# Hybrid encoder block: transposes by a scaled identity, another order on VectorE and in the router, permuted rows, and fp32 gathers

**Profiler page.** The page is one execution under the profiler, slowest core; times in us unless marked ns, Lnnn a source line. Parts: engine busy times, 40 slices in busy tenths (PEclk is TensorE's granted clock), DMA queues, the critical chain, the costliest instruction groups (busy, mean ns, idle before and its releaser), DMA issues.

```text
span 1176.2 us, 13972 instructions
## 1 busy us (share of the span) xinstructions
PE 1064.3 (90%) x5773; PEld 514.8 (44%) x5773; DVE 344.3 (29%) x667; ACT 196.3 (17%) x295; POOL 28.4 (2%) x26
## 2 busy tenths in 40 slices
PE   6989979999999999899889888988899889988987
PEld 5767879863333333333333333333333333333332
DVE  6789655641212121212121111211112112211211
ACT  4544633440001001000100010001000100000001
POOL 2200001110000000000000000000000000000000
PEclk9999989989999999999999999999999999999999
DMA  9332576758999999999999999999999999999995
GB/s 279 110 120 73 178 215 223 307 227 369 431 437 430 429 429 428 429 437 431 430 429 429 428 435 433 431 429 429 428 430 436 431 430 429 429 428 436 432 419 235
DMA packets 45322, 435.74 MB, mean 370 GB/s; under 512 B 4946, under 2 KB 23467, under 8 KB 28077
## 3 DMA queue, kind: packets, MB, share of 16 engines
q1 hardware_dynamic: 44632, 433.69, 88.7%
q10 hardware_dynamic: 662, 1.65, 0.5%
HBM read 433.69 MB, written 1.05 MB: 370 GB/s over the span
## 4 chain that ended last, share of the span: by engine, by line
PE 57%; DMA 30%; DVE 7%; ACT 3%; issue 1%; SPq 0%; DVEq 0%; ACTq 0%
DMA ring<-in_expert_w 30%; PE ps L988 24%; PE ps L1043 12%; PE ps L1065 5%; ACT shared L1423 2%; PE ps L658 1%; PE ps L660 1%; PE ps L659 1%; PE ps L964 1%; PE ps L1009 1%; DVE slot_parts L451 1%; DMA ring<-in_w_in 1%; PE ps L935 1%; PE ps L864 1%; PE ps L974 1%
## 5 line engine op out<-in xcount | busy, mean ns | idle before, releaser
L988 PE MATMUL ps<-ring,shared 128*64 128x512 f32 x2048 | 452.7, 597 | 30.8 <-DMA ring<-in_expert_w 30.5
L988 PEld LDWEIGHTS ps<-ring,shared 128*64 128x64 f32 x2048 | 148.1, 138 | 315.7 <-issue 263.9
L1043 PE MATMUL ps<-ring,shared 128*64 128x512 f32 x1024 | 228.7, 599 | 11.2 <-ACT shared L1423 11.0
L1433 ACT ACTIVATE shared<-shared 128x512 f32<-128x512 f32 x31 | 19.6, 633 | 706.7 <-DVE shared L1850 706.7
L1043 PEld LDWEIGHTS ps<-ring,shared 128*64 128x64 f32 x1024 | 71.4, 137 | 149.0 <-issue 133.2
L1850 DVE TENSOR_SCALAR shared<-ps 128x512 f32<-128x512 f32 x31 | 21.4, 692 | 386.1 <-PE ps L988 386.1
L1863 DVE COPY shared<-ps 64x512 f32<-64x512 f32 x31 | 21.2, 683 | 326.4 <-PE ps L1043 326.4
L658 PE MATMUL ps<-u_parts,slot_parts 128*128 128x256 f32 x224 | 65.7, 294 | 9.5 <-DVE mixer_rests L1714 5.4
L451 DVE TENSOR_TENSOR slot_parts<-ring,slot_parts 128x2048 fp32r<-128x2048 f32 x24 | 55.4, 2307 | 44.0 <-ACT slot_parts L1211 44.0
L659 PE MATMUL ps<-slot_parts 128*128 128x256 f32 x224 | 64.7, 289 | 0.0
L660 PE MATMUL ps<-u_parts,slot_parts 128*128 128x256 f32 x224 | 64.7, 289 | 0.0
(11 more groups left out here) (275 smaller groups left out, 802.9 us busy)
## 6 DMA issues: line engine op xcount, KB each, us to landing
ring<-in_expert_w SPq DMA_DIRECT2D x61, 4096.0 KB, 28.2
ring<-in_expert_w SPq DMA_DIRECT2D x67, 2048.0 KB, 30.2
ring<-in_w_in SPq DMA_DIRECT2D x17, 1024.0 KB, 6.6
ring<-in_expert_w SPq DMA_DIRECT2D x6, 1024.0 KB, 31.2
ring<-in_w_out SPq DMA_DIRECT2D x4, 1024.0 KB, 8.8
ring<-in_w_hyena_up SPq DMA_DIRECT2D x2, 1024.0 KB, 6.3
ring<-in_w_attn_up SPq DMA_DIRECT2D x4, 512.0 KB, 13.0
xh<-in_x SPq DMA_DIRECT2D x2, 512.0 KB, 3.7
```

The lines of the kernel that those rows point to most:

```text
L988: mm = pe.matmul(hid[h * 64:(h + 1) * 64, b, :], cols[:, k, :], w[:, c * 512:(c + 1) * 512], start=False, stop=(k == 7), skip_group_check= ...
L1043: mm = pe.matmul(ybk[h * 64:(h + 1) * 64, :], lhs, w[:, kk, wd * 512:(wd + 1) * 512], start=False, stop=(f == 7), skip_group_check=True)
```

**Timings so far.**

| what | value |
|---|---|
| time, median of 3 runs (lowest, highest) | 1187.77 us (1180.69, 1188.88) |
| profiled execution: its own time, its span | 1178.06 us, 1176.2 us |
| TensorE busy | 1064.3 us, 90% |
| VectorE, ScalarE, GpSimd busy | 344.3, 196.3, 28.4 us |
| read from HBM | 433.69 MB, 370 GB/s over the span |
| chain that ended last | TensorE 57%, DMA 30%, VectorE 7%, ScalarE 3% |

**Task.**

```
u = RMSNorm(x) * norm1_g
proj = u @ w_in        # Hyena v,x1,x2 | q,k,v | two gates
y_hy = Hyena(...)      # short conv, then two long convolutions by FFT, filters from a small sine MLP
y_at = GQA attention with per-head RMSNorm and rotary positions
h = x + (sigmoid(g_hy) * (y_hy @ w_hyena_up) + sigmoid(g_at) * (y_at @ w_attn_up)) @ w_out
hn = RMSNorm(h) * norm2_g
logits = hn @ router_w + router_b          # top 4 of 32 experts, softmax over the four
out = h + sum over experts e of gate_e * (swiglu(hn[tokens of e] @ w1[e] + b1[e]) @ w2[e] + b2[e])
```

**Change tried.** The transposes of x become fp32 matmuls against an identity scaled by 1/rms, and the gain is applied by ScalarE and VectorE as they take the result out of PSUM. The filter's first arguments, the matmuls that turn the norm row, the second filter product, part of the router and one copy of h into PSUM change places. GpSimd writes hn in permuted order, so that a gather reads adjacent columns, and all gathers use fp32 hn and an fp32 selection. The three bf16 parts and the instructions that made them are gone.

```diff
 GROUPS = (
-    [f"uT{i}" for i in range(4)] + ["vec", "fv", "f1"] + ["z0", "z1", "f2", "z2", "z3"]
+    ["g1", "fv", "f1"] + [f"uT{i}" for i in range(4)] + ["vec"] + ["z0", "z1", "f2", "z2", "z3"]
     + [f"h{t}{c}" for t in range(2) for c in range(4)] + ["row0", "row1"]
     + ["q0", "q1", "kv0", "kv1"]
-    + ["nrm0", "nrm1", "cn"] + [f"kf0{r}{f}" for f in (1, 0) for r in range(2)]
+    + ["nrm0", "nrm1", "kf001", "kf011", "cn", "kf000", "kf010"]
     + [f"z{i}" for i in range(4, 8)]
     + [f"kf1{r}{f}" for f in (1, 0) for r in range(2)]
...
-        g1b = ringw(4, 0, 1024)
-        u = ringw(6, 0, 2048).rearrange("p (t n) -> p t n", t=2)
+        squares = ringw(6, 0, 2048).rearrange("p (t n) -> p t n", t=2)
+        scaled_eye = ringw(5, 0, 256).rearrange("p (t n) -> p t n", t=2)
+        g1row = ringw(5, 256, P, KD)
         spec = ringw(6, 0, 2048).rearrange("p (r f n) -> p r f n", r=2, f=2)
...
-            sp.dma_start(g1b, norm1_g.partition_broadcast(P)).then_inc(in_name["g1b"], 16)
...
+            pe.wait_ge(in_name["g1"], 16)
+            end(pe.transpose(begin("g1")[:, 0:KD], g1row, ident[0:KD, 0:KD]), "g1")
+            pe.wait_ge(in_name["fvec"], 64)
+            bk = begin("fv")
+            end(pe.transpose(bk[0:FHID, 0:4], frow, ident[0:4, 0:4]), "fv")
+            pe.wait_ge(in_name["feats"], 16)
+            pe.wait_ge(in_name["fw1"], 16)
+            bk = begin("f1")
+            end(pe.matmul(bk[0:FHID, 0:T], fw1, feats, start=True, stop=True), "f1")
             for t in range(2):
                 pe.wait_ge(u_ready, t + 1)
                 for i in range(4):
                     bk = begin(f"uT{i}")
                     for k in range(2):
-                        mm = pe.transpose(bk[:, (2 * k + t) * P:(2 * k + t + 1) * P],
-                                          u[:, t, (2 * i + k) * P:(2 * i + k + 1) * P], ident)
+                        mm = pe.matmul(bk[:, (2 * k + t) * P:(2 * k + t + 1) * P], xh[:, t, (2 * i + k) * P:(2 * i + k + 1) * P],
+                                       scaled_eye[:, t, :], start=True, stop=True, skip_group_check=True)
                     if t == 1:
                         end(mm, f"uT{i}")
 
             pe.wait_ge(in_name["rows"], 48)
             bk = begin("vec")
             end(pe.transpose(bk[:, 0:56], rows, ident[0:56, 0:56]), "vec")
-            pe.wait_ge(in_name["fvec"], 64)
...
 
             def filter_spectrum(o):
                 for f in (1, 0):
+                    if o == 0 and f == 0:
+                        pe.wait_ge(nrow_ready, 1)
+                        bk = begin("cn")
+                        for j in range(8):
+                            mm = pe.matmul(bk[:, j:j + 1], nrow[:, j * P:(j + 1) * P], ones[0:1, 0:1], start=True, stop=True)
+                        end(mm, "cn")
                     for r in range(2):
                         g = f"kf{o}{r}{f}"
                         bk = begin(g)
...
                 end(mm, g)
+
+            def router(t, half):
+
+                wait_drained(pe, f"th{t}{half}")
+                for k in range(4 * half, 4 * half + 4):
+                    mm = pe.matmul(ps[:, BANK["lg"], t * NE:(t + 1) * NE], hnT[:, k, t * P:(t + 1) * P], rw[:, k, :],
+                                   start=(k == 0), stop=(k == 7))
+                return mm
...
+                            if t == 1 and h == 0:
+                                pe.wait_ge(rw_ready, 1)
+                                begin("lg")
+                                router(0, 0)
                 if i < 3:
                     mm.then_inc(out_used, 1)
...
             start_from_h(0, 0)
             start_from_h(0, 1)
-            start_from_h(1, 0)
 
...
                     for t in range(2):
-                        for a in range(3):
-                            first_col = kk // W1_ROWS * W1_ROWS * P + kk % W1_ROWS
-                            mm = pe.matmul(bank[:, k * P:(k + 1) * P], parts[:, a, t, first_col:first_col + W1_ROWS * (P - 1) + 1:W1_ROWS],
-                                           sel[:, t, :], start=(t == 0 and a == 0), stop=(t == 1 and a == 2))
-                mm.then_inc(t_full, 1)
-
-            def gather_first(half, bank=tbk):
-
-                for k in range(4):
-                    kk = 4 * half + k
-                    for t in range(2):
-                        first_col = kk // W1_ROWS * W1_ROWS * P + kk % W1_ROWS
-                        mm = pe.matmul(bank[:, k * P:(k + 1) * P], hn[:, t, first_col:first_col + W1_ROWS * (P - 1) + 1:W1_ROWS],
-                                       selF[:, t, :], start=(t == 0), stop=(t == 1))
+                        mm = pe.matmul(bank[:, k * P:(k + 1) * P], hn[:, t, kk * P:(kk + 1) * P],
+                                       sel[:, t, :], start=(t == 0), stop=(t == 1))
                 mm.then_inc(t_full, 1)
 
...
             pe.wait_ge(sel_ready, 1)
-            gather_first(0)
+            gather(0, 0, 1, 1)
             wait_drained(pe, "rk")
-            gather_first(1, ybk)
+            gather(0, 1, 1, 1, ybk)
 
             def overflow_places():
 
...
                     pe.wait_ge(loads_of(4)[0], 16)
 
             products_of_hidden(0, wait_first_chunk, 2, xg[:, 0, :, 0:SLOTS], after={1: overflow_places, 3: overflow_lists})
+            start_from_h(1, 0)
             start_from_h(1, 1).then_inc(comb, 1)
             pe.wait_ge(pad_rows, 2)
             pe.wait_ge(b2_placed, 192)
...
                 use = it * 10 + (3, 6, 8, 10)[j]
                 if j == 0:
                     turn_gates(use, it * 2 + 1)
-                    for t in range(2):
-                        pe.wait_ge(lo_ready[t], 1)
                     gather(1, 0, use + 1, it * 2 + 2)
...
 
+            act.dma_start(g1row, norm1_g[0].rearrange("(c p) -> c p", p=P)).then_inc(in_name["g1"], 16)
+            act.dma_start(feats, c_tab[0:FEMB, C_FEAT:C_COLS]).then_inc(in_name["feats"], 16)
+            act.dma_start(fw1, filt_w1[0]).then_inc(in_name["fw1"], 16)
             act.wait_ge(dve_step, 2)
             act.activation(mark[:, 4:5], mark[:, 5:6], ACT.Sqrt)
 
-            for t in range(2):
+            for t in range(TT):
                 act.wait_ge(in_x[t], 16)
-                act.activation(u[:, t, :], xh[:, t, :], ACT.Square, accum_out=stat[:, t:t + 1]).then_inc(x_ss, 1)
-            act.wait_ge(x_var, 1)
-            act.activation(stat[:, 4:6], stat[:, 2:4], ACT.Sqrt).then_inc(x_std, 1)
+                act.activation(squares[:, t, :], xh[:, t, :], ACT.Square, accum_out=stat[:, t:t + 1]).then_inc(x_ss, 1)
+                act.wait_ge(x_var, t + 1)
+                act.activation(stat[:, 4 + t:5 + t], stat[:, 2 + t:3 + t], ACT.Sqrt).then_inc(x_std, 1)
             def round_unit(n):
 
...
             for i in range(4):
                 wait_filled(act, f"uT{i}")
-                act.copy(uhi[:, 2 * i:2 * i + 2, :].rearrange("p k t -> p (k t)"), ps[:, BANK[f"uT{i}"], :]).then_inc(uhi_ready, 1)
+                if i == 0:
+                    wait_drained(act, "g1")
+                for k in range(2):
+                    act.activation(uhi[:, 2 * i + k, :], ps[:, BANK[f"uT{i}"], k * T:(k + 1) * T], ACT.Copy,
+                                   scale=g1k[:, 2 * i + k:2 * i + k + 1]).then_inc(uhi_ready, 1)
 
             act.copy(tile_of(unit_parts(0)[0], 1), tile_of(unit_raw(0), 1)).then_inc(unit_hi, 1)
             act.dma_start(fw3[0:FHID, :], filt_w3[0]).then_inc(in_name["fw3"], 16)
...
                     take_probs(j + 2)
+            act.wait_ge(spec_ready, 5)
             open_gate([f"ga{i}" for i in range(4)], gat, UNIT["ga2"], UNIT["hu1"])
             for i in range(4):
                 wait_drained(act, f"ib{i}")
...
 
-            def first_part(t):
-                act.wait_ge(hn_ready, 4)
-                act.copy(parts[:, 0, t, :], hn[:, t, :]).then_inc(hi_ready, 1)
-
-            def second_part(t):
-                act.wait_ge(res_ready[t], 1)
-                act.copy(parts[:, 1, t, :], resid[t]).then_inc(mid16_ready, 1)
-
             act.wait_ge(h_rstd, 1)
             for t in range(2):
                 for w in range(2):
                     act.wait_ge(hg_ready, 2 * t + w + 1)
                     part = hn[:, t, w * 512:(w + 1) * 512]
                     act.activation(part, part, ACT.Copy, scale=stat[:, 56 + t:57 + t]).then_inc(hn_ready, 1)
-            first_part(0)
-
             wait_drained(act, "lg")
             act.activation(gate[:], gate[:], ACT.Exp).then_inc(r_exp, 1)
-            first_part(1)
-
             def take_turn(dst, count, bank=7):
 
...
 
-            v.wait_ge(x_ss, 2)
-            v.tensor_scalar(stat[:, 2:4], stat[:, 0:2], 1.0 / D, EPS, ALU.mult, ALU.add).then_inc(x_var, 1)
-            v.wait_ge(x_std, 1)
-            link(v.reciprocal(stat[:, 6:8], stat[:, 4:6]))
-            v.wait_ge(in_name["g1b"], 16)
-            for t in range(2):
```

(118 more changed lines are left out.)

**Effect.** Run time stayed within half a per cent, down by 0.44%.

The changed kernel takes 1176.96 us (median of 18 runs, 1175.85 to 1178.03), the kernel before 1181.82 us (median of 18 runs on the same chips, 1176.89 to 1190.54). The ratio is 0.9956, 95% interval 0.9935 to 0.9978: 0.4% less. The spread is as telling as the median. Of the 18 runs of before, 8 lie at 1186.88 to 1190.54 us and 10 at 1176.9 to 1182.9; all 18 runs after lie within 2.2 us. The profiled executions, 1178.06 and 1176.35 us with spans of 1176.2 and 1174.2, are both from the lower end. The lower ten of before have a median of 1179.0 us, 2.0 above the changed kernel; the rest of the 4.9 us between the medians comes from the upper eight.

What follows compares the result with a forecast made beforehand. Expert weights streaming at 430 GB/s were taken as the bound, startable earlier only through the chain before the first gather's end. Savings summed to 12 us, added gather time being absorbed, giving 1176 us, range 1164 to 1186.

Steps and rivals of the forecast that it cites:

- the start: Kernel start: broadcast gain and a 2.5 us VectorE pass go, transposes wait for small transfers; 1.5 us saved.
- The norm row's matmuls: Moving the norm's matmuls: gains nothing, because VectorE sets that stretch.
- The bank drained before the second filter product: TensorE idle 5.9 us between 140 and 180; draining the first attention gate's bank first saves about 5 us.
- Router and copies of h: Before the first gather: one of three PSUM copies leaves the rank matmuls' way, router moves forward; 1.5 us saved.
- The first gather: Fp32 gather ahead of the expert loop: adjacent columns cut 241 ns to about 115 ns an instruction; 4.0 us saved.
- The strongest rival: Gathers: 241 ns belong to fp32 with 128 moving columns, not stride; about 1215 us; slower overall given 0.08.
- The later gathers: 30 gathers in the loop: each from 1.54 to about 1.85 us, 9 us added, absorbed by waiting for DMA.
- The premise: Expert weights stream at full DMA share from about 260 us; only time saved before the first gather's end counts.

**Why the prediction came out as it did.**

The prediction was 1176 us, from 1187.8, with a gain of 12 us in sum. The time is 1177.0, in the range, but the gain is 4.9 us in the medians and 2.0 us between two traces with the clock up over the filter taps. The kernel before turned out at 1181.8 us over 18 runs, two of its first three having been from the upper of two groups of executions. The size of the gain was wrong, by more than half, and that the time came out within 1 us of the forecast is luck: the forecast was counted down from a median that was 6 us too high, and its gains were 9 us too many.

The measured gain has two parts. The changed kernel gains 3.1 us ahead of the first expert product, by a faster first gather, a shorter wait behind the second filter product and a faster way through the router, less a start that is 6.4 us worse and 2.0 us lost at the filter spectra. And it has none of the executions that are some 9 us longer in the kernel before, those in which a wait of 1.3 us ahead of the filter taps is followed by 17 us at half the clock.

- **The failed step: the start.** It was priced as a gain of 1.5 us, with the waits for small transfers as a mere deduction. It is a loss of 6.4 us: the first projection matmul starts at 21.53 instead of 15.12. Three things make it. The transposes of x stand behind the filter's transposes, which wait until 10.31 for a transfer of 0.2 KB, and so begin 1.9 us later. As fp32 matmuls against a scaled identity they are 32 instructions in 6.42 us, where the transposes before were 16 in 3.59; the prediction put this at nothing. And the rest of the first weight tile comes behind eight rests of u on VectorE: moving that one instruction back brought the first projection to 17.21, of which 3.5 us are its own and 0.85 a small transfer that landed sooner. The transposes, later and longer, are left with 2.9 of the 6.4 us. The prediction looked at what VectorE no longer does (2.5 us) and not at which instruction TensorE's first real matmul waits for.
- **The norm row's matmuls** were priced at nothing. The stretch behind them, from the even spectra of the first filter to the second filter, got 2.0 us longer (15.5 against 13.5 us). With the old order put back alone it still took 15.1 us. Of the 2.0 us, 1.8 are the four matmuls of the first even spectra, which took 3.75 us at a clock of 0.50 and 1.96 in the kernel before, where the clock had been down earlier and was back. So the order itself costs about 0.4 us by one trace of each, and the rest is where the low clock happens to lie.
- **The bank drained before the second filter product** was priced at 5 us and gave 4.2 (a delay of 7.5 us at the second filter's spectra is 3.3 us at the Hyena up-projection). No run put this back alone; the figure is read between the two traces.
- **Router and copies of h** were priced at 1.5 us and gave 2.5. The copies ran at half clock before (six instructions in 5.28 us) and at full clock after (four in 1.80 us), so that an estimated 1.7 us, for the four that are left, is the clock. This is no accident of one execution: all three profiled kernels with the old order of the router took 5.28 us for the six, and all five with the new one 1.80 us for the four.
- **The first gather**: priced at 4.0 us, measured 3.9 (7.71 to 3.81 us, 241 to 119 ns an instruction). The strongest rival, that 241 ns belong to fp32 with 128 moving columns, is refuted by the same comparison: type and shape are the same, only the stride of the stationary columns went. With the gather part alone put into the kernel before, the first gather took 3.81 us as well. The Trainium skill, "SBUF — State Buffer", section "Door 1: The DMA port swizzle", says that SBUF is read in lines of 16 bytes and that each access which goes on to a new line costs extra. Four fp32 words apart is one word a line, and the trace agrees: twice the time. The same note counts a stride of 4 for fp32 as still free; here it was not, and the measurement decides.
- **The later gathers** were priced at 1.85 us each and take 2.07 (1.54 before). The added 16 us over thirty of them, not 9, were absorbed for the most part by waits, though by the waits for weights only to one half: those fell by 7.9 us, and those for VectorE ahead of the gate transposes from 12.1 to 7.9 us. From the first product to the last copy of the result the loop took 1.4 us longer (919.0 against 917.6).
- **The premise held**: what is gained ahead of the first expert product reaches the end nearly one for one. Over eight profiled executions the first product moved from 245.2 to 260.2 us, and the time from it to the last copy of the result stayed at 917.6 to 921.0 us.

The sum by the traces: +6.4 at the start, 0.9 of it made up before the spectra, +2.0 at the spectra, −4.2, −2.5 and −3.9: 3.1 us early at the first product, 1.8 at the last copy, 2.0 at the end.

**The cause that the prediction did not have** is what most of the measured 4.9 us is made of: 2.9 of them, as the lower group of the kernel before lies only 2.0 us above the changed kernel. The kernel before has two groups of executions, at 1177 to 1183 and at 1186 to 1192 us: 29 of its 64 runs are in the upper, and one, at 1184.9, is in neither. TensorE waits 1.3 us for the filter's second sine ahead of the filter taps; when the clock falls there to 0.50 (1.2 GHz), it stays down through the taps and into the q projection, 17 us in one trace and about 20 us in two others, with TensorE busy all along, and that costs 6 to 10 us. Sixteen unused matmuls in the gap took the whole upper group away: 1180.8 us with no run above 1182.0, where 8 of 15 runs of the kernel before on the same chip were above 1186. In the changed kernel the late start does the same by accident. TensorE begins its projections 6 us later, the sine is ready when they end, there is no wait, and all 18 runs are at 1176 to 1178. Making the start better by one moved instruction brought the wait back (1.8 us), and all 10 runs took 1183.9 to 1187.5 us. With the old start and the gap filled, the kernel took 1174.2 us. That is 2.8 us better than the change (4.1 us at the last copy of the result, between two traces), which is what the new start costs once the clock is held up. The low clock itself was read in traces of three kernels with the wait, one of them the kernel before with nothing but its gathers changed. No execution of the kernel before itself from its upper group was profiled, so for it the cause rests on that trace, on the filled gap, and on its mean clock, in 46 of its runs 0.975 to 0.983 in those above 1185 us and 0.982 to 0.990 in those below. Why the clock falls behind the same wait in some executions and not in others stays open. The Trainium skill, "TensorE: Matmul & The Clock Gate", section "HAM oscillation — how this bites in real kernels", warns that idle gaps between matmuls bring the clock down. These traces agree, but with shorter gaps than that section's example has: here 1.3 us was enough in about half of the executions.

**What to carry to other kernels.**

When the times of a kernel fall into two groups, read the granted clock in windows of a few microseconds ahead of asking what a change removes: a short wait of TensorE in front of long fp32 matmuls can cost several times its length (1.3 us of it cost some 9 us here), and a change that seems to gain or lose may only close or open that gap. When a matmul by a scaled identity is to take the place of a transpose, count its instructions: in fp32 it had two where the transpose had one, and 6.42 us where the transposes took 3.59. When a start is reordered, follow the instruction that the first large matmul waits for, through every engine's order, since small transfers and one subtraction set it here. Where a stationary fp32 operand is read with a stride of four words, permute it once where it is written, if an engine off the chain writes it anyway.

**What the runs showed of the hardware.**

- A fallen clock stayed at 0.50 for 17 to 20 us of back-to-back work. TensorE ran the filter taps in that time (fp32, 65 rows) and the first part of the q projection, in which it came back to 1.00. In the projections themselves it was back sooner: 0.50 from 21 to 27 us in the changed kernel, and from 24 to 27 us in the kernel before with its gap filled.
- The clock also fell without a wait: in the kernel before it went from 1.00 (236 to 238 us) to 0.50 (240 to 244 us) with TensorE busy throughout, on the router's matmuls with 32 moving columns.
- fp32 matmuls of 128x128 by 128: 119 ns an instruction (two per matmul) with adjacent stationary columns, 241 ns with columns 16 bytes apart. bf16 matmuls of the same shape took 64 ns with columns 8 bytes apart (24 in 1.54 us).
